# Moving one of two residual additions per tile from VectorE to GpSimd

## What was changed

The product with the gate stays on VectorE. The addition to x of each tile's second half moves to GpSimd, which runs it ahead of the tile's `stat` instructions and counts it in a semaphore of its own; those who waited for VectorE's count now wait for the two counts.

```diff
         g_x3 = sem("g_x3")
+        g_x3b = sem("g_x3b")
...
             def final_squares(s, t):
                 T = s * NT + t
-                e.wait_ge(g_x3, 2 * (T + 1))
+                e.wait_ge(g_x3, T + 1)
+                e.wait_ge(g_x3b, T + 1)
...
                         if n >= 3:
-                            e.wait_ge(g_x3, n - 2)
+                            e.wait_ge((g_x3, g_x3b)[(n - 3) % 2], (n - 3) // 2 + 1)
...
-                        e.tensor_tensor(out=gt[n % 3][:], in0=bk(b), in1=gt[n % 3][:], op=ALU.mult).then_inc(back[b], 1)
-                        gone(("pl", s, t, nh))
-                        e.tensor_tensor(out=x1[:, t, ns], in0=x1[:, t, ns], in1=gt[n % 3][:], op=ALU.add).then_inc(g_x3, 1)
+                        prod = e.tensor_tensor(out=gt[n % 3][:], in0=bk(b), in1=gt[n % 3][:], op=ALU.mult)
+                        prod.then_inc(back[b], 1)
+                        if nh == 0:
+                            gone(("pl", s, t, nh))
+                            e.tensor_tensor(out=x1[:, t, ns], in0=x1[:, t, ns], in1=gt[n % 3][:],
+                                            op=ALU.add).then_inc(g_x3, 1)
...
                 for t in range(-4, NT):
                     if t >= 0:
                         T = s * NT + t
+                        b, _, n = B.at[("pl", s, t, 1)]
+                        e.wait_ge(back[b], n)
+                        e.tensor_tensor(out=x1[:, t, 512:1024], in0=x1[:, t, 512:1024], in1=gt[(2 * T + 1) % 3][:],
+                                        op=ALU.add).then_inc(g_x3b, 1)
                         rstd_of(stat, 4 * (T % 16), q_sq, T + 1, q_rstd)
```

## The program it belongs to

```python
        h = rmsnorm(x, ple_norm[i])
        gate = jax.nn.sigmoid(jnp.einsum('bsd,de->bse', h, w_ple_gate[i]) + b_ple_gate[i])
        x = x + jnp.einsum('bsp,pd->bsd', p[i], w_ple[i]) * gate

    return rmsnorm(x, final_norm)
```

## Baseline

| | |
|---|---|
| time, median of 3 runs | 3557.09 us (3553.44 to 3560.31) |
| the profiled execution's own time | 3557.76 us |
| its span, slowest core | 3556.2 us |
| spans of all 8 cores | 3531.3 to 3556.2 us |
| TensorE busy | 3104.0 us (87%) |
| VectorE busy | 1492.4 us (42%) |
| ScalarE busy | 1345.1 us (38%) |
| GpSimd busy | 409.5 us (12%) |

### Its profile

One profiled execution on the slowest core, in us unless ns is written; L12 is line 12 of the kernel. 1 busy time (PEld: TensorE's weight loads), 2 busy tenths in 40 slices (PEclk: granted clock), 3 DMA queues, 4 the chain that ended last, 5 costly groups with the idle time before them and its releaser, 6 DMA issues.

```text
span 3556.2 us, 59963 instructions; the slowest of 8 cores (3531.3 to 3556.2 us)
## 1 busy us (share of the span) xinstructions
PE 3104.0 (87%) x21808; PEld 1661.0 (47%) x21808; DVE 1492.4 (42%) x2417; ACT 1345.1 (38%) x1793; POOL 409.5 (12%) x616
## 2 busy tenths in 40 slices
PE   2898887888999799999938988888889997999998
PEld 1354443444544346648423544444445443475484
DVE  3665445454433411112846654453544334211228
ACT  3476454355522210110634764553554222101116
POOL 2000001001110110111220000010001101101113
PEclk9899998998999899999959999889989998999999
DMA  7101101001343666555260011110013436565642
GB/s 162 13 2 31 13 7 19 7 7 11 32 36 66 113 78 83 72 76 91 101 153 13 2 31 13 12 14 7 7 12 32 42 72 113 72 89 67 85 76 95
DMA packets 270077, 180.06 MB, mean 51 GB/s; under 512 B 99042, under 2 KB 255458, under 8 KB 268772
## 3 DMA queue, kind: packets, MB, share of 16 engines
q0 software_dynamic: 252224, 113.00, 26.8%
q1 hardware_dynamic: 17572, 63.22, 5.3%
HBM read 272.40 MB, written 16.78 MB: 81 GB/s over the span
## 4 chain that ended last, share of the span: by engine, by line
PE 74%; DVE 11%; issue 6%; DMA 3%; ACT 3%; POOL 2%; DVEq 0%; SPq 0%; ACTq 0%; POOLq 0%
PE ps L441 50%; PE ps L633 8%; PE ps L569 7%; PE ps L604 6%; ACT pt L858 2%; DVE onm L1106 1%; DVE rt L1074 1%; PE ps L425 1%; DMA wslot<-w_ffn_up 1%; DVE odf L1119 1%; DVE onm L1121 1%; DMA xsA<-x 1%; DVE ubf L1073 1%; DVE KT L1080 1%; PE ps L578 1%
## 5 line engine op out<-in xcount | busy, mean ns | idle before, releaser
L858 ACT ACTIVATE pt<-ps 128x1024 bf16<-128x1024 f32 (+1 forms) x960 | 833.1, 896 | 636.0 <-PE ps L604 388.1
L441 PE MATMUL ps<-h2T,wslot 128*128 128x512 bf16 x2816 | 612.5, 381 | 46.5 <-DMA wslot<-w_ffn_up 46.5
L633 PE MATMUL ps<-Vbuf,pt 128*128 128x129 bf16 (+1 forms) x6528 | 479.2, 219 | 0.8 <-issue 0.8
L441 PEld LDWEIGHTS ps<-h2T,wslot 128*128 128x128 bf16 x2816 | 276.2, 98 | 380.6 <-issue 52.0
L633 PEld LDWEIGHTS ps<-Vbuf,pt 128*128 128x128 bf16 x6528 | 370.3, 101 | 160.5 <-issue 102.2
L604 PE MATMUL ps<-QT,KT 64*128 64x512 bf16 (+7 forms) x1920 | 412.6, 366 | 29.1 <-ACT pt L858 24.9
L569 PE MATMUL ps<-hT,wslot 128*128 128x512 bf16 x1024 | 308.9, 432 | 74.1 <-DVE QT L1080 44.8
L886 ACT ACTIVATE sg<-ps 128x512 f32<-128x512 f32 x176 | 105.1, 597 | 648.4 <-PE ps L441 648.4
L1195 DVE TENSOR_TENSOR hid<-ps,sg 128x512 bf16<-128x512 f32 x176 | 121.7, 692 | 530.4 <-PE ps L441 506.9
L441 PE MATMUL ps<-hT,wslot 128*128 128x512 bf16 (+1 forms) x1408 | 320.8, 382 | 0.0
L441 PE MATMUL ps<-wslot,hid 128*128 128x256 bf16 x2816 | 310.0, 273 | 0.0
(11 more groups left out here) (137 smaller groups left out, 3122.3 us busy)
## 6 DMA issues: line engine op xcount, KB each, us to landing
wslot<-w_ffn_gate POOLq DMA_DIRECT2D x44, 512.0 KB, 6.5
wslot<-w_ffn_up POOLq DMA_DIRECT2D x44, 512.0 KB, 8.3
wslot<-w_ffn_down POOLq DMA_DIRECT2D x16, 1408.0 KB, 12.5
wslot<-w_in POOLq DMA_DIRECT2D x64, 256.0 KB, 5.3
xsA<-x SPq DMA_DIRECT2D x32, 512.0 KB, 4.9
xsD<-x SPq DMA_DIRECT2D x32, 512.0 KB, 3.9
y<-ys SPq DMA_DIRECT2D x32, 512.0 KB, 2.7
Ct<-rope_tabs SPq DMA_DIRECT2D x4, 1024.0 KB, 9.9
```

The lines of the kernel that those rows point to most:

```text
L441: ins = e.matmul(out, lhsT=lh, rhs=rh, start=i == 0, stop=i == n - 1)
L633: ins = e.matmul(out, lhsT=p[:, c0:c0 + 128], rhs=vv, start=begin, stop=True, skip_group_check=True)
L858: e.activation(out=p, in_=sc, func=AF.Exp, scale=SC_M if kind == "m" else SC_D).then_inc(back[r], 1)
```

## Timing with the edit

Run time stayed within half a per cent, up by 0.17%.

The change makes the kernel slower by a little: the ratio to the kernel before is 1.0017 with a 95% interval of 1.0009 to 1.0025, about 6 us (3 to 9 us) of 3557 us. The profiled execution took 3566.57 us where the one of before took 3557.76 us; the cores' spans are 3537.0 to 3565.0 us where they were 3531.3 to 3556.2 us. Cores differ by up to 28 us within one execution, so the spans cannot carry a difference of 6 us. The stage of the change can: it repeats on all eight cores within 0.2 us.

The account below looks back on a forecast made before the run. It took TensorE as nearly full in the last stage, its waits made by a power, normalized tile, transposes loop. Middles near nothing plus 0.5 to 1 us per sequence end gave about plus 1 us: 3558 us, range 3549 to 3575 us.

Parts of the forecast that it names:

- the mechanism: Last stage: GpSimd's addition, queued right behind the power, and VectorE's normalized tile; whichever starts first holds up the other.
- 0.2% class: Whole kernel: time within 0.2% of the kernel before, chance 0.60; faster had 0.10 and slower 0.30.
- The ceiling of the gain: Middle of the last stage: TensorE loses only 2.9 us to the normalized tile, so at most about 3 us a sequence.
- 0.43 us back from the power: GpSimd's nstat power, no longer started beside VectorE's addition: 0.98 us becomes 0.55 us, 0.43 us gained per two tiles.
- The term that was mis-sized: Middle of the stage: up to 0.64 us lost per two tiles where GpSimd's addition goes ahead of the normalized tile.
- close to nothing on average: Balance per two tiles of the shorter power, 0.43 us gained, against up to 0.64 us lost to the addition.
- the 3 us either way: Middle of the stage: estimated balance between minus 3 and plus 3 us a sequence.
- The length of the addition: GpSimd's moved addition: lower bound 0.69 us, VectorE's time for it; upper bound twice that, 1.4 us.
- The ends: End of each sequence: nothing hides the last addition, and at the first weight loads stand behind it; adds 0.5 to 1 us.
- The way to 23 us slower: Every normalized tile: a 1.4 us addition shuts VectorE out, 0.7 us net a tile, 32 tiles, 23 us, so 3580 us.

## Looking back

### Why the prediction was right, and which term was too small

The prediction was 3558 us, within 3549 to 3575 us, most likely no change and rather slower than faster. The kernel became slower by a factor of 1.0017 (1.0009 to 1.0025), about 6 us, of which about 1 us had been forecast. The prediction named the mechanism, that GpSimd's addition and VectorE's normalized tile hold each other up, and put what it costs in the middle of a stage at nothing on average. It stayed within its 0.2% class only narrowly: the interval of the measured difference reaches 0.25%.

**The main cause.** GpSimd's addition, whose two operands lie in SBUF, and a VectorE instruction with two tensors in SBUF shut each other out. The addition waits in GpSimd's queue behind the power (the second of the two small `nstat` instructions) that VectorE's normalized tile also waits for. It starts 0.17 us ahead of the normalized tile, which then takes 2.17 us instead of 1.28 us. The normalized tile lies in the loop that paces the stage: from it to its transposes, the products of TensorE, the sigmoid and the squares on ScalarE, the power, and the normalized tile two tiles on. That loop takes 11.36 us per two tiles where it took 11.04 us, and so the middles of the two stages lost 5.4 us; the ends of the two sequences lost another 1.55 us. With the addition cut to one column, in the same place and under the same semaphores, the normalized tile took 1.28 us and the middle of the stage, from its first to its last sigmoid, 80.9 to 81.0 us, against 85.2 us with the whole addition and 82.4 to 82.6 us before. The Trainium skill says the same of the ports (SBUF — State Buffer, "SBUF: two separate sides" and "Who interferes with whom"): a VectorE instruction with two inputs in SBUF contends with a GpSimd instruction that reads SBUF, and whichever starts first holds the shared pair for the whole instruction. The traces agree for the long instructions: of the normalized or output tile and GpSimd's addition, whichever went second ended 1.08 to 1.13 us after the first one's end, while a VectorE product with one operand in PSUM kept its 0.68 us beside the addition. They do not agree for GpSimd's single-column instructions, which VectorE does not wait for: its addition that started 0.23 us into a `stat` power of 0.55 us kept its 0.69 us.

**The ceiling of the gain held.** The prediction took TensorE's 2.9 us of waits per sequence as the most that the stage could give back. With GpSimd's addition cut to one column, the stage gave back 1.4 and 1.7 us, so that taking 0.69 us a tile off VectorE was worth about 0.1 us a tile. VectorE's busy time was not what paced the stage; the loop through ScalarE, GpSimd, VectorE and TensorE was. The prediction had in that loop only the power, the normalized tile and the transposes.

**The power did get shorter.** The prediction counted 0.43 us back from the power that ran beside VectorE's second addition. The power did go from 0.97 to 0.55 us, and GpSimd's steps of the loop got shorter by 0.55 us in all, since the `stat` power ahead of it also went from 0.83 to 0.55 us.

**The term that was mis-sized.** The prediction let the addition cost up to 0.64 us per two tiles "where the addition goes ahead of the normalized tile", a bound that it does not derive, and took the balance as "close to nothing on average". The addition cost 0.89 us, and the race was no matter of averages: all 13 normalized tiles of a sequence that met an addition took 2.14 to 2.18 us, on every core. Both candidates are released by one event, the end of the power: the addition started at the very end of it, 3501.31 us, and the normalized tile, which needs the power's result from another engine, 0.17 us later. So GpSimd won every time. The balance was +0.32 us per two tiles, and the middle lost 2.6 to 2.8 us a sequence, just inside the 3 us either way that the prediction allowed. The forecast of the total came close because this whole balance is small, not because its size was foreseen.

**The length of the addition.** It was bounded by 0.69 and 1.4 us; it measured 1.26 to 1.27 us undisturbed. One column took 0.19 us, so the other 511 took about 1.08 us, 2.1 ns each. The Trainium skill (GPSIMD Engine Reference, "2.1 Instruction dispatch") gives about 2.5 cycles per element for two-input operations; an estimate from that page at the 1.2 GHz it states is 1.07 us for 512 elements, and the measured slope agrees.

**The ends.** The prediction gave 0.5 to 1 us to each sequence's end, because nothing hides the last addition there. They grew by 0.98 and 0.57 us, 1.55 us in all. The prediction's own terms sum to 1 to 2 us here, and its total of plus 1 us takes the low end. With the last tile's addition alone back on VectorE, the ends fell from 15.23 to 13.98 us and from 7.20 to 6.27 us while the middle stayed at 85.2 us. With the addition cut to one column they took 14.16 and 6.13 us, though it still started 1.9 us after its product, behind GpSimd's work for the tile before: here too it is the length that costs.

**The way to 23 us slower.** The prediction's worst case had 1.4 us shut VectorE out in front of every normalized tile. That happens, with 1.26 us, in front of 13 of the 16 of a sequence, and costs 5.4 us in the middle of the two stages, not 23. A full turn of the loop takes two tiles and passes one normalized tile, so 0.89 us counts once per two tiles, and 0.55 us of it comes back from GpSimd's shorter instructions.

**The other order is no way out.** With two tiny instructions ahead of the addition, the normalized tile starts first and takes 1.28 us, but the addition takes 2.31 us, the final squares on ScalarE wait for it, and a tile takes 6.44 us instead of 5.68 us: the middle of the stage grew to 91.9 us. Whether another order of ScalarE's squares would let the change pay was not tried.

### What to carry to other kernels

Before work moves from VectorE to GpSimd, list which VectorE instructions around it read two tensors of SBUF: here the moved addition did not run beside those, it took turns with them, and it was longer (1.27 us for 0.69 us). Then look at what releases it: an instruction at the head of GpSimd's own queue goes ahead of a VectorE instruction that waits for GpSimd's result, as it did here in all 13 cases of a sequence, so a move that looks like a tie can lose every time if that VectorE instruction lies in the loop that paces the stage. A VectorE that is busy 86% of a stage (72.05 us of 84 us here) need not be what paces it; the ceiling is the wait of the engine that is nearly full, and cutting the work to one column shows how much of that can be had.

### What the runs showed of the hardware that was not expected

- GpSimd's instructions on a single column are hit as well. The power takes 0.55 us alone, and 0.97 to 1.07 us when a VectorE addition with both operands in SBUF runs beside it; in the kernel with the one-column addition it started 0.03 us after such an addition and ended 0.41 us behind its end. The reverse was not seen: VectorE's addition that started 0.23 us into a power of 0.55 us kept its 0.69 us.
- In one arrangement turns alternated. With the normalized tile first, GpSimd's addition was let in between it and the output tile, though VectorE had both back to back: the addition ended 1.13 us after the normalized tile, and the output tile 1.08 us after the addition.
